# Expert weight tiles fetched expert by expert instead of up tiles first: a two-layer trunk with a mixture of experts on one Trainium2 core

## The chip, the cores and the metric

The kernel runs on one core of one Trainium2 chip. The metric is the device time of one execution in microseconds (us). Three runs of the kernel before took 1284.86 to 1287.16 us, median 1286.85 us.

## What is computed

A decoder trunk of two residual layers on 256 tokens of width 1024, all in float32. Each layer has a mixer (stick-breaking attention beside a convolution module in layer 0, a pooling mixer in layer 1) and then a mixture of experts: 64 experts of hidden width 256, of which each token takes 8, and a shared expert. The change concerns the routed experts alone:

```python
def body(acc, blk):                       # one block of rows owned by one expert e
    tok_b, w_b, e = blk
    xb = xpad[tok_b]
    hb = jax.nn.silu(xb @ w1[e]) * (xb @ w3[e])
    yb = (hb @ w2[e]).astype(jnp.float32) * w_b[:, None]
    return acc.at[tok_b].add(yb), None

def moe_ffn(h, w_router, bias, w1, w3, w2, s1, s3, s2):
    idx, wts = route(xf, w_router, bias)
    routed = routed_experts(xf, idx, wts, w1, w3, w2)
    shared = (jax.nn.silu(xf @ s1) * (xf @ s3)) @ s2
    return (shared.astype(jnp.float32) + routed).astype(h.dtype).reshape(B, S, D)
```

w1 and w3 of one expert are 1024 x 256, w2 is 256 x 1024: three matrices of 1 MB each (1,048,576 bytes), 64 experts, two layers.

## The kernel before

**The weights' way.** All large weights pass through one buffer in SBUF, `ring`, with 15 slots of 1 MB. SP issues every transfer into it, one after another in program order; before each it waits on a semaphore until the slot's last reader is done. In the expert phase the 15 slots are five cells of three slots: slot 0 and 1 of a cell hold an expert's w1 and w3 (its two up tiles), slot 2 holds its w2 (its down tile). Expert number n of the order goes to cell n mod 5.

**Groups.** The experts are sorted by their token counts, and 60 of them are worked off in 28 groups of 1, 2 or 4 experts that share the 128 rows of a step (`group_columns`, L43 to L53). Groups 0 and 1 have two experts each. Then come wide groups (one expert, 128 rows) and narrow groups (four experts, 32 rows each) by turns: groups 2, 4, ..., 14 are wide, groups 3, 5, ..., 13 are narrow. Groups 15 to 26 have two experts each, group 27 has one. The last four experts run in a loop behind them (`run_up`, `run_down`). A narrow and a wide group together are five experts, so a narrow group always uses the cells of the narrow group before it, and a wide group the cell of the wide group before it.

**What PE does in a group** (`group`, L1545 to L1574): `up` waits for the landing of all up tiles of the group's experts, then multiplies (L1347) and, with its last matmul, signals `up_filled`. Then come gather matmuls for the next group (L1330), the scatter of the group before (L1392), transposes, and `down`, which waits for all down tiles of the group and multiplies (L1380); its last matmul signals `down_filled`. Then the next group's `up` follows.

**What SP does for a group** (`load_group`, L438 to L455): it reads the group's expert numbers from a table that the core has computed (L444), and issues the group's tiles. For an expert from number 5 on it waits, for an up tile, until `up_filled` of the group that used the cell last, for a down tile until `down_filled` of that group:

```python
owner = EXPERTS[n - CELLS][0]
sp.wait_ge(main[l].up_filled if kind < 2 else main[l].down_filled, owner + 1)
```

Here `kind` 0 and 1 are the up tiles and 2 is the down tile. The order before: all up tiles of the group's experts, then all down tiles. The call itself is `load_expert` (L432 to L436, the DMA on L434).

Of the kernel before, what the change touches and what calls it, by code (L numbers as in the profile page):

```python
# [39 lines left out]
CELLS = 5  # L40
# [51 lines left out]
def trunk(nc, x_d, vec_d, ada_w, ada_b, ev_w_in, ev_w_out, od_w_in, od_w_grp, od_w_out,  # L92
          w_router, moe_bias, w1, w3, w2, s1, s3, s2, final_g, out_d):
    with ExitStack() as ctx:
# [3 lines left out]
        def sem(name):  # L98
            return ctx.enter_context(nc.semaphore(name))
# [105 lines left out]
        landed = [sem(f"landed{s}") for s in range(NSLOT + SIDE)]  # L205
# [98 lines left out]
        main = [Flow(f"main{l}", l) for l in range(2)]  # L304
# [5 lines left out]
        EXPERTS = [(g, j) for g in range(NG) for j in range(len(COLUMNS[g]))]  # L310
        FIRST = [EXPERTS.index((g, 0)) for g in range(NG)]
# [59 lines left out]
        for l, units in enumerate((even_units, odd_units)):  # L371
# [3 lines left out]
            for n, (g, j) in enumerate(EXPERTS):  # L375
                for i in range(3):
                    s = 3 * (n % CELLS) + i
# [6 lines left out]
        def unit_source(unit):  # L384
            kind, l, i = unit
            if kind == "ada":
                g, k = i
                row = ada_w[l].rearrange("(p k) (s n) -> p k s n", k=KD, n=D)[:, k]
                return (row[:, 0:2], row[:, 2:6:3], row[:, 3:5])[g]
            if kind == "in":  # L390
                name, hk = i
                w, c = (ev_w_in if l == 0 else od_w_in), SECTION_COL[name]
                return w.rearrange("(p k) n -> p k n", k=KD)[:, hk * 4:hk * 4 + 4, c:c + 512]
            if kind == "out":
                w = ev_w_out if l == 0 else od_w_out
                return w.rearrange("(i r p) n -> i p r n", r=2, p=P)[i]
            if kind == "grp":
                return od_w_grp.rearrange("g (r p) n -> p (g r) n", p=P)
            return (s1, s3, s2)[i][l].rearrange("(p k) n -> p (k n)", p=P)

        def slot_view(s, rows):
            return ring[:, s, :].rearrange("p (k n) -> p k n", k=rows)
# [13 lines left out]
        @block.sync  # L416
        def _(sp):
            sp.dma_start(x[:], x_d.rearrange("(c p) d -> p c d", p=P)).then_inc(x_landed, 16)

            last_trips = []  # L420

            def wait_occupant(who):

                if who == "run up":
                    sp.wait_ge(main[0].up_filled, last_trips[0] + NG)
                elif who == "run down":
                    sp.wait_ge(main[0].down_filled, last_trips[0] + NG)
                elif who is not None:
                    sp.wait_ge(*who)


            def load_expert(l, s, i, e, landing):  # L432

                sp.dma_start(ring[:, s, :],  # L434
                             (w1, w3, w2)[i][l, bass.ds(e, 1)].rearrange("o (p k) n -> p (o k n)", p=P)
                             ).then_inc(landing, 16)  # L436

            def load_group(l, g, prev):  # L438

                cols = COLUMNS[g]  # L440
                if g < FIXED // 2:
                    who = cols
                else:
                    who = [sp.value_load(ctl[0:1, TAB_O + c:TAB_O + c + 1], min_val=0, max_val=E - 1) for c in cols]  # L444
                for kinds in ((0, 1), (2,)):
                    for j in range(len(cols)):
                        n = FIRST[g] + j
                        for kind in kinds:
                            s = 3 * (n % CELLS) + kind
                            if n < CELLS:  # L450
                                wait_occupant(prev[s])
                            else:
                                owner = EXPERTS[n - CELLS][0]
                                sp.wait_ge(main[l].up_filled if kind < 2 else main[l].down_filled, owner + 1)
                            load_expert(l, s, kind, who[j], landed[s])  # L455

            def load(rows):
                for unit, s, who in rows:
                    wait_occupant(who)
                    kind = unit[0]  # L460
                    if kind == "ada":
                        dst = ring[:, s, :].rearrange("p (s n) -> p s n", s=2)
                    elif kind == "shared":
                        dst = ring[:, s, :]
                    else:
                        dst = slot_view(s, {"in": 4, "out": 2, "grp": KD}[kind])
                    sp.dma_start(dst, unit_source(unit)).then_inc(landed[s], 16)

            for l in range(2):
                load(schedule[l][:-1])  # L470
                prev = schedule[l][-1]
                for g in range(FIXED // 2):
                    load_group(l, g, prev)
                if l == 0:
                    sp.wait_ge(logits_filled, 1)
                    sp.dma_start(wr[:].rearrange("p k e -> p (k e)"),
                                 w_router[1].rearrange("(p k) e -> p (k e)", k=KD)).then_inc(router_landed, 16)
                else:
                    sp.wait_ge(x_added, 3 * TC)
                    sp.dma_start(gates[:, 0, :], final_g[0].partition_broadcast(P)).then_inc(final_landed, 16)  # L480
                sp.wait_ge(order_ready, l + 1)
                for g in range(FIXED // 2, NG):
                    load_group(l, g, prev)

                sp.wait_ge(ctl_ready, l + 1)
                trips = sp.value_load(ctl[0:1, 0:1], min_val=1, max_val=TRIPS - 2)
                last_trips.append(trips)
                with sp.Fori(0, trips) as i:
                    who = []
                    for j in range(RUN):  # L490
                        c = sp.value_load(ctl[0:1, bass.ds(i * RUN + (TAB_C + j), 1)], min_val=0, max_val=E)
                        who.append(sp.value_load(ctl[0:1, bass.ds(c + TAB_O, 1)], min_val=0, max_val=E - 1))
                    for j in range(RUN):
                        sp.wait_ge(run_up_free[l][j], i + 1)
                        for n in range(2):
                            load_expert(l, 3 * RUN_CELL[j] + n, n, who[j], run_up_landed[l])
                    for j in range(RUN):
                        sp.wait_ge(run_down_free[l][j], i + 1)
                        load_expert(l, 3 * RUN_CELL[j] + 2, 2, who[j], run_down_landed[l])
            sp.wait_ge(stored, 16 * 2 * TC)  # L500
# [1262 lines left out]
```

## Time and profile before

| | |
|---|---|
| median of 3 runs | 1286.85 us (1284.86 to 1287.16) |
| the profiled execution: time | 1286.71 us |
| its span, first to last instruction | 1284.7 us |
| mean granted TensorE clock, share of full | 0.968 |
| PE busy | 1194.7 us, 93% of the span |
| DVE, ACT busy | 363.3 us (28%), 319.4 us (25%) |
| read from HBM | 485.70 MB, mean 379 GB/s over the span |
| expert tiles (`ring<-in_moe_w`) | 384 transfers of 1024 KB, median 18.5 us from issue to landing |

Busy times of the engines overlap. PE busy is no measure of the work that is done: matmuls at a low granted clock count as busy too. The time from issue to landing contains the wait behind transfers that were issued earlier. The expert phases run from about 224 to 688 us (layer 0) and from about 806 to 1270 us (layer 1).

### The profile page before, as it was taken

The page shows a single profiled execution, that of the slowest core. Times are in us where ns is not written, and L with a number is a line of the kernel's source. Part 1 is how long each engine was busy: PE and PEld are TensorE (multiplying, and loading weights), DVE is VectorE, ACT ScalarE, POOL GpSimd, SP SyncE. Part 2 cuts the span into 40 slices and gives each one's busy share as a digit, 9 for nine tenths or more (in the row PEclk, how much of TensorE's full clock was granted, in tenths as well). Part 3 has the DMA queues.
Part 4 walks back from the last instruction along what each step waited for, and adds up shares of the span by engine and source line. Part 5 has one row for each costly group of instructions (what it writes and reads, how often), then busy time and mean ns, then how long its engine had stood idle before and what let it go on. Part 6 is the DMA issues. An engine that isn't in the chain of part 4 may idle for free.

```text
span 1284.7 us, 16205 instructions
## 1 busy us (share of the span) xinstructions
PE 1194.7 (93%) x6220; PEld 635.2 (49%) x6220; DVE 363.3 (28%) x1140; ACT 319.4 (25%) x570; POOL 10.0 (1%) x44
## 2 busy tenths in 40 slices
PE   5999899999788899999999999999788999999996
PEld 1866447455343444455455747455334444444553
DVE  0495236222112212222124427122112212222124
ACT  1124422222212222222223212222112212222223
POOL 2000000000000000000000000000000000000000
PEclk8899999999888999999999999999889989999998
DMA  9998729899999999999999586699999999999994
GB/s 366 394 416 364 298 80 416 341 391 421 422 421 420 422 420 421 420 421 421 421 422 400 236 331 248 244 392 421 421 422 420 422 420 421 421 420 421 421 421 169
DMA packets 77533, 487.82 MB, mean 380 GB/s; under 512 B 7816, under 2 KB 8968, under 8 KB 23440
## 3 DMA queue, kind: packets, MB, share of 16 engines
q1 hardware_dynamic: 76288, 485.26, 92.1%
q10 hardware_dynamic: 1168, 1.52, 0.3%
q8 instruction: 50, 0.82, 0.3%
q14 instruction: 27, 0.22, 0.0%
HBM read 485.70 MB, written 1.05 MB: 379 GB/s over the span
## 4 chain that ended last, share of the span: by engine, by line
PE 71%; DMA 22%; SPq 3%; DVE 2%; ACT 1%; issue 1%; DVEq 0%; ACTq 0%
PE PS L1347 26%; DMA ring<-in_moe_w 18%; PE PS L1380 10%; PE PS L1296 7%; PE PS L1330 6%; PE PS L1392 5%; PE PS L1317 4%; PE PS L1257 3%; SPq L434 2%; DMA ring<-in_ada_w 2%; PE PS L1475 2%; DMA ring<-in_od_w_in 1%; PE PS L1537 1%; PE PS L1422 1%; PE PS L1405 1%
## 5 line engine op out<-in xcount | busy, mean ns | idle before, releaser
L1347 PE MATMUL PS<-ring,xg 128*32 128x512 f32 (+2 forms) x928 | 206.6, 633 | 26.0 <-DMA ring<-in_moe_w 25.9
L1347 PE MATMUL PS<-ring,xn 128*64 128x512 f32 (+2 forms) x992 | 206.6, 632 | 24.4 <-DMA ring<-in_moe_w 24.4
L1380 PE MATMUL PS<-ring,hidT 128*64 128x512 f32 (+2 forms) x960 | 203.7, 596 | 1.4 <-DVE hidT L1049 1.4
L1347 PEld LDWEIGHTS PS<-ring,xg 128*32 128x32 f32 (+2 forms) x928 | 71.0, 141 | 159.2 <-issue 159.2
L1347 PEld LDWEIGHTS PS<-ring,xn 128*64 128x64 f32 (+2 forms) x992 | 69.2, 137 | 158.8 <-issue 157.3
L1054 DVE SCALAR_TENSOR_TENSOR yl<-PS,wslot,yh 128x1024 fp32r<-128x1024 f32 x58 | 74.4, 1283 | 227.2 <-ACT yh L713 227.2
L1046 DVE TENSOR_TENSOR hid<-PS,hid 128x256 f32<-128x256 f32 x58 | 24.6, 425 | 365.6 <-ACT hid L703 365.6
L1330 PE MATMUL PS<-hot,xh 128*128 128x256 f32 x448 | 126.4, 315 | 1.3 <-ACT xg L689 1.3
L703 ACT ACTIVATE hid<-PS 128x256 f32<-128x256 f32 x58 | 22.3, 385 | 410.3 <-PE PS L1347 399.2
L1380 PEld LDWEIGHTS PS<-ring,hidT 128*64 128x64 f32 (+2 forms) x960 | 64.0, 133 | 99.5 <-issue 92.5
L1330 PE MATMUL PS<-hot,xl 128*128 128x256 f32 x448 | 111.4, 282 | 0.0
L1330 PEld LDWEIGHTS PS<-hot,xh 128*128 128x128 f32 x448 | 84.8, 189 | 37.6 <-issue 35.5
L713 ACT ACTIVATE yh<-PS,wslot 128x1024 fp32r<-128x1024 f32 x58 | 64.6, 1114 | 154.5 <-PE PS L1380 146.1
L1296 PE MATMUL PS<-hT,ring 128*128 128x256 f32 x384 | 87.9, 390 | 1.8 <-ACT hT L609 1.6
L1392 PE MATMUL PS<-yl,hotT 128*128 128x512 f32 x224 | 89.3, 399 | 0.0
L1392 PE MATMUL PS<-yh,hotT 128*128 128x512 f32 x224 | 88.4, 395 | 0.0
L1330 PEld LDWEIGHTS PS<-hot,xl 128*128 128x128 f32 x448 | 85.3, 190 | 4.8 <-issue 4.8
L1296 PEld LDWEIGHTS PS<-hT,ring 128*128 128x128 f32 x384 | 74.1, 195 | 16.9 <-issue 6.5
L689 ACT ACTIVATE xn<-PS,shf,scl 128x256 f32<-128x256 f32 x112 | 57.2, 561 | 46.8 <-PE PS L1330 46.8
L689 ACT ACTIVATE xg<-PS,shf,scl 128x256 f32<-128x256 f32 x112 | 57.2, 561 | 38.1 <-PE PS L1330 38.1
L1257 PE MATMUL PS<-ring,condr 128*32 128x512 f32 x384 | 50.5, 646 | 14.8 <-DMA ring<-in_ada_w 14.8
L1049 DVE COPY hidT<-PS 128x256 f32<-128x256 f32 x58 | 24.6, 424 | 130.3 <-PE PS L1357 130.3
(247 smaller groups left out, 933.5 us busy)
## 6 DMA issues: line engine op xcount, KB each, us to landing
ring<-in_moe_w SPq DMA_DIRECT2D x384, 1024.0 KB, 18.5
ring<-in_ada_w SPq DMA_DIRECT2D x48, 1024.0 KB, 13.0
ring<-in_ev_w_in SPq DMA_DIRECT2D x10, 1024.0 KB, 15.9
ring<-in_sh_w SPq DMA_DIRECT2D x6, 1024.0 KB, 14.4
ring<-in_ev_w_out SPq DMA_DIRECT2D x4, 1024.0 KB, 11.7
ring<-in_od_w_in SPq DMA_DIRECT2D x4, 1024.0 KB, 16.9
ring<-in_od_w_out SPq DMA_DIRECT2D x4, 1024.0 KB, 13.9
x<-in_x SPq DMA_DIRECT2D x1, 1024.0 KB, 5.5
```

Source lines behind the costliest of these rows:

```text
L434: sp.dma_start(ring[:, s, :], (w1, w3, w2)[i][l, bass.ds(e, 1)].rearrange("o (p k) n -> p (o k n)", p=P)).then_inc(landing, 16)
L689: ins = nc.scalar.activation(xg[gp][:, k, :], PS[:, 7, (k % 2) * GW:(k % 2 + 1) * GW], ACT.Identity, scale=scl[:, 1, k:k + 1], bias=shf[:, ...
L713: nc.scalar.activation(yh[:].rearrange("p (b n) -> p b n", b=2), PS[:, 4:6, :], ACT.Copy, scale=wslot[:, 0:1]).then_inc(f.y_high, 1)
L1054: V.scalar_tensor_tensor(out=yl[:].rearrange("p (b n) -> p b n", b=2), in0=PS[:, 4:6, :], scalar=wslot[:, 0:1], in1=yh[:].bitcast(F32).rea ...
L1257: ins = M(PS[32 * j:32 * j + 32, ADA_BANK[l, g], :], condr[:, k, :], cols, start=(k == 0), stop=(k == KD - 1))
L1296: ins = M(piece_bank(i), w[:, sub * P:(sub + 1) * P], hT[:, k, :], start=(m == 0), stop=(m == KD - 1))
L1317: ins = M(PS[:, 2 * c + h, :], mixT[:, kk, c * P:(c + 1) * P], wv[:, r, h * 512:(h + 1) * 512], start=(kk == 0), stop=(kk == KD - 1))
L1330: ins = M(PS[:, 7, o:o + GW], half[:, c, k, :], hot[:, gp, c, :], start=(n == 0), stop=(n == 3))
L1347: ins = M(PS[o:o + rows, 6, :], xg[gp][:, k, first_slot + o:first_slot + o + rows], w13[:, :, k, :], start=(k == 0), stop=(k == KD - 1))
L1380: ins = M(PS[o:o + rows, 4 + h, :], hidT[:, m, o:o + rows], slot_view(slots[2][0], 2)[:, m, h * 512:(h + 1) * 512], start=(m == 0), stop=( ...
L1392: ins = M(PS[:, 2 * c + h, :], hotT[:, c, 0:P], part[:, h * 512:(h + 1) * 512], start=False, stop=False, skip_group_check=True)
L1475: ins = M(PS[:, 5 - j, m * HB:(m + 1) * HB], wv[:, k, m::2], hT[:, k, :], start=(k == 0), stop=(k == KD - 1))
```

## The change

In `load_group` the loop over kinds moves inside the loop over experts. For each expert of the group SP now issues the two up tiles and then the down tile, each behind the same wait as before. Nothing else is changed; lines behind L445 move up by one.

```diff
-                for kinds in ((0, 1), (2,)):
-                    for j in range(len(cols)):
-                        n = FIRST[g] + j
-                        for kind in kinds:
-                            s = 3 * (n % CELLS) + kind
-                            if n < CELLS:
-                                wait_occupant(prev[s])
-                            else:
-                                owner = EXPERTS[n - CELLS][0]
-                                sp.wait_ge(main[l].up_filled if kind < 2 else main[l].down_filled, owner + 1)
-                            load_expert(l, s, kind, who[j], landed[s])
+                for j in range(len(cols)):
+                    n = FIRST[g] + j
+                    for kind in range(3):
+                        s = 3 * (n % CELLS) + kind
+                        if n < CELLS:
+                            wait_occupant(prev[s])
+                        else:
+                            owner = EXPERTS[n - CELLS][0]
+                            sp.wait_ge(main[l].up_filled if kind < 2 else main[l].down_filled, owner + 1)
+                        load_expert(l, s, kind, who[j], landed[s])
```

SP's instructions for narrow group 5 of layer 0, from the second of its four experts on, in the kernel before. `in_moe_w1` and `in_moe_w3` are the up tiles, `in_moe_w2` is the down tile, an ISA row computes an address, and `x4` stands for four such rows; `main0_up_filled` and `main0_down_filled` are the semaphores above, of layer 0.

```order
L434 ISA [waits main0_up_filled]
L434 DMA ring<-in_moe_w1 128x2048
L434 DMA ring<-in_moe_w3 128x2048 [waits main0_up_filled]
L434 ISA [waits main0_up_filled]
L434 DMA ring<-in_moe_w1 128x2048
L434 DMA ring<-in_moe_w3 128x2048 [waits main0_up_filled]
L434 ISA [waits main0_up_filled]
L434 DMA ring<-in_moe_w1 128x2048
L434 DMA ring<-in_moe_w3 128x2048 [waits main0_up_filled]
L434 DMA ring<-in_moe_w2 128x2048 [waits main0_down_filled] x4
```

The same group in the changed kernel, its first two experts:

```order
L434 ISA [waits main0_up_filled]
L434 DMA ring<-in_moe_w1 128x2048
L434 DMA ring<-in_moe_w3 128x2048 [waits main0_up_filled]
L434 DMA ring<-in_moe_w2 128x2048 [waits main0_down_filled]
L434 ISA [waits main0_up_filled]
L434 DMA ring<-in_moe_w1 128x2048
L434 DMA ring<-in_moe_w3 128x2048 [waits main0_up_filled]
L434 DMA ring<-in_moe_w2 128x2048 [waits main0_down_filled]
```

The wait for `main0_down_filled` now stands ahead of the up tiles of the second, third and fourth expert; before, it stood behind all of them.

SP's instructions for one of the later groups of two experts in layer 0, before:

```order
L434 ISA [waits main0_up_filled]
L434 DMA ring<-in_moe_w1 128x2048
L434 DMA ring<-in_moe_w3 128x2048 [waits main0_up_filled]
L434 ISA [waits main0_up_filled]
L434 DMA ring<-in_moe_w1 128x2048
L434 DMA ring<-in_moe_w3 128x2048 [waits main0_up_filled]
L434 DMA ring<-in_moe_w2 128x2048 [waits main0_down_filled] x2
```

In the changed kernel such a group reads like the eight rows of two experts above: the first expert's down tile has moved ahead of the second expert's up tiles. In these groups the two experts' cells were used last by two different groups, the first expert's by the older one.

## Rows read from the trace of the kernel before

**Rows 1.** The page, part 2: GB/s moved in 40 equal slices of the span.

```profile
GB/s 366 394 416 364 298 80 416 341 391 421 422 421 420 422 420 421 420 421 421 421 422 400 236 331 248 244 392 421 421 422 420 422 420 421 421 420 421 421 421 169
```

**Rows 2.** Waits, whole span: engine line, awaited, us in total, times, longest.

```profile
PE PS L1347 <- DMA ring<-in_moe_w: 50.3, 10, 7.6
```

**Rows 3.** Waits of SP's queue, whole span, same columns.

```profile
SPq L434 <- PE PS L1347: 299.3, 51, 14.3
SPq L434 <- PE PS L1380: 242.4, 46, 6.6
```

**Rows 4.** Chain of waits, longest pieces: start us, us, what (x64: narrow up step).

```profile
267.96 7.05 PE PS L1347 x64
278.88 19.82 DMA ring<-in_moe_w
298.83 7.11 PE PS L1347 x64
...
336.35 8.63 PE PS L1347 x64
...
410.85 8.92 PE PS L1347 x64
423.35 24.65 DMA ring<-in_moe_w
448.13 9.02 PE PS L1347 x64
...
479.84 7.02 PE PS L1347 x32
...
849.89 7.05 PE PS L1347 x64
...
880.84 7.11 PE PS L1347 x64
...
1030.33 9.75 PE PS L1347 x64
```

**Rows 5.** Windows: stretch, us, engines' busy us, PEclk, DMA share, GB/s.

```profile
410.85:448.13 37.28, 31.59 (x176) 15.68 (x177) 6.70 (x23) 7.85 (x14) 0.00 (x0) 0.91 1.01 421
509.73:524.61 14.88, 14.88 (x79) 7.29 (x76) 3.32 (x11) 3.92 (x7) 0.00 (x0) 1.00 1.01 421
405.10:410.85 5.75, 0.00 (x1) 0.03 (x2) 1.28 (x1) 1.11 (x1) 0.00 (x0) 0.73 1.01 417
410.85:414.55 3.70, 3.70 (x20) 1.09 (x24) 0.00 (x0) 0.00 (x0) 0.00 (x0) 0.50 1.02 423
239.00:254.00 15.00, 15.00 (x76) 7.34 (x73) 3.85 (x15) 4.08 (x8) 0.00 (x0) 1.00 0.79 315
```

**Rows 6.** Timeline of PE, 405 to 429 us: start, us, instruction; group 11's steps.

```profile
410.85 8.88 PE L1347 MATMUL PS<-ring,xg 128*32 128x512 f32 x64 [5.79 <-DMA ring<-in_moe_w]
...
424.08 3.64 PE L1380 MATMUL PS<-ring,hidT 128*32 128x512 f32 x32
```

**Rows 7.** Line L434 in 419.5 to 424, then 424 to 428: issues, landings.

```profile
L434 SPq DMA_DIRECT2D ring<-in_moe_w x8: 332/356/382, 419.9 to 423.3; - x8
...
DMA to landing us min/median/max: 10.7/17.6/24.6
...
L434 SPq DMA_DIRECT2D ring<-in_moe_w x1: 333/333/333, 427.8 to 427.8; - x1
...
DMA to landing us min/median/max: 22.7/22.7/22.7
```

**Rows 8.** Line L434 in 275 to 279, then 245 to 247, same columns.

```profile
L434 SPq DMA_DIRECT2D ring<-in_moe_w x8: 332/354/628, 275.2 to 278.9; - x8
...
DMA to landing us min/median/max: 4.9/13.0/19.8
...
L434 SPq DMA_DIRECT2D ring<-in_moe_w x4: 332/357/686, 245.4 to 246.9; - x4
...
DMA to landing us min/median/max: 4.9/7.9/10.9
```

**Rows 9.** Line L434 in 457 to 459, same columns.

```profile
L434 SPq DMA_DIRECT2D ring<-in_moe_w x4: 333/354/379, 457.4 to 458.8; - x4
...
DMA to landing us min/median/max: 10.5/13.5/16.5
```

## The prediction

> **What bounds the kernel now.** I read the page first. Its GB/s line [rows 1] shows two long plateaus at 420 to 422 GB/s, one in each layer: the expert phases. Any order of the same transfers costs time only if it breaks such a plateau. The waits by engine [rows 2] say what PE waits for there: weight tiles before the up matmuls (L1347), 10 times, 50.3 us in all, five in each layer. PE does not wait for a down tile anywhere near as long; such a wait is not among the rows of that view. SP, which issues every tile in the order in which the program is written, waits for PE [rows 3]: 299.3 us for up steps to end (a slot for an up tile is free), 242.4 us for down steps (a slot for a down tile). Those waits cost nothing now, because tiles that were issued earlier are still landing.
>
> The chain of waits [rows 4] shows where the ten waits are: narrow groups 5, 7, 9, 11 and 13. Their up steps begin at 298.83, 336.35, then every 37.3 us up to 448.13, and in layer 1 from 880.84 to 1030.33. Between them the chain is "DMA, then up step", nothing else. One narrow group and one wide group are 15 tiles, and the stretch of one such pair, 37.28 us, has the DMA engines at full share and 421 GB/s [rows 5]: a tile takes 37.28/15 = 2.485 us. So this part is bound by the transfers' rate. In the later groups of two experts, PE is busy for 14.88 of 14.88 us and the DMA is full as well (6 x 2.485 = 14.9) [rows 5]: nothing that is lost earlier can be won back there.
>
> **How the queue survives now.** Take narrow group 11. Its up step runs from 410.85 to 419.73 and its down step ends at 427.72 [rows 6]. At 419.9 SP issues eight up tiles in a row; the first lands 10.7 us later, at 430.6, so the tile ahead of it lands at 428.1: a backlog of 8.4 us when the slots come free [rows 7]. The first down tile is issued at 427.8, right when the down step has freed its slot [rows 7], with eight tiles still ahead of it (it lands 22.7 us later). The 8 us between the end of up and the end of down are covered by the up tiles.
>
> **The change, part by part.** The number of tiles, bytes, address computations and table reads is the same, and PE, DVE, ACT and POOL keep their order; what moves is SP's order within a group.
>
> *Groups 0 to 4.* Their up steps follow one another without waiting for a tile now. The first down tile of group 3 goes out when group 0's down step ends, with the queue otherwise idle, and the eighth up tile lands a few us earlier than group 3 wants it. I cost this at nothing; PE's own work is the cover.
>
> *Narrow groups 5 to 13, five in each layer: the cost.* Now SP issues two up tiles, then waits for the previous narrow group's down step, and the other six up tiles queue behind that wait. The cycle from one narrow up step's end to the next one's start is:
> - 8.05 us until the down step has ended and the first down tile is issued (419.73 to 427.8) [rows 6, 7];
> - 4.9 us until that tile lands, which is what a tile takes when nothing is ahead of it [rows 8]. That nothing is ahead follows: when the up step starts, only one down tile and the wide group's three tiles (9.9 us) are left in the queue; the up step takes 9, and the two new up tiles are 5 us more, less than 12.95;
> - 8 more tiles up to the last up tile: 8 x 2.485 = 19.9 us;
> - 0.13 us from landing to PE's start (423.35 + 24.65 to 448.13) [rows 4];
> - an unknown: after an idle queue a tile often comes late. Eight tiles issued from 275.2 on end at 298.70 (278.88 + 19.82) [rows 4, 8], where 4.9 + 7 x 2.485 would give 297.5: 1.2 us more. Four tiles from 245.4 on show none: 246.9 + 10.9 is 245.4 + 4.9 + 3 x 2.485 [rows 8]. Bounds 0 and 1.2; I take 0.9, since the longer run is nearer to the nine tiles here.
>
> Sum 33.9 us. By the Trainium skill's page "DMA: Bandwidth & Descriptors" (section on the anatomy of one DMA, a fit for the gpsimd path), a transfer takes 2.0 us plus its bytes at 436 GB/s, 4.4 us for 1 MB; by its figures the sum would be about 32.8 and the whole loss some 11 us smaller. This queue's own rows (4.9 and 2.485) speak for the larger one, and I use them.
>
> The up step itself is slow after an idle stretch: after 5.75 us without matmuls the granted clock is 0.50, that is 1.2 GHz, from 410.85 to 414.55 [rows 5], and the step takes 8.92 where those at full clock take 7.05 [rows 4]. The eight slowed ones run from 8.63 to 9.75 [rows 4]; mean 9.2. PE's idle stretch now grows to 33.9 - 8.0 - 14.9 = 11 us, so all five per layer are slowed, group 5 with them (now 7.11). How long the clock stays low after 11 us no row shows: I take 9.2, with 8.63 and 9.75 as ends.
>
> A cycle is then 33.9 + 9.2 = 43.1 us against 37.3.
> - Layer 0: group 3's up step ends at 275.01 [rows 4]; group 5 starts at 308.9 instead of 298.83 (+10.1); four cycles take 172.4 instead of 149.3 (+23.1); group 13's up step 9.2 instead of 9.02 (+0.2): +33.4 us.
> - Layer 1: from 856.94, group 5 at 890.8 instead of 880.84 (+10.0); 172.4 instead of 149.5 (+22.9); 9.2 instead of 9.75 (-0.55): +32.4 us.
>
> *Wide groups and down tiles.* A wide group's tiles go out after the fourth down tile and land within 10 us of the narrow up step's start; PE wants them 17 us after it. The last down tile lands 2.5 us after that start and is wanted 13 us after it. Cover enough: nothing.
>
> *Groups of two experts.* The first down tile now stands ahead of the second expert's up tiles. For group 15 those land at 12.95 + 2 x 2.485 = 17.9 us after group 13's up step ends, and are wanted after 8 + 14.9 = 22.9: 5 us to spare. Now it is 4.5: the last of four tiles issued at 458.8 lands 16.5 later, at 475.3, for 479.84 [rows 9, 4]. Later down tiles wait for an older group than the up tiles behind them do, so SP is not held up. Nothing.
>
> Sum: +65.8 us on the profiled execution's 1286.7 us (the median of the runs shown is 0.1 higher): **1352 us**. With both unknowns at their low ends the cycle is 32.97 + 8.63 = 41.6 and the loss 51 us; at their high ends 34.2 + 9.75 = 43.9 and 74 us.
>
> **Rivals.**
> - *The wait stays hidden.* If the backlog at the end of a narrow up step were 5.5 us or more (12.95 less three tiles), the queue would not run dry and the pair would stay at 37.3 us: 1287 us. For it: the backlog is 8.4 now. Against: of that, the four down tiles have moved ahead of the up step's start, and 9.9 - 9 leaves under 1 us.
> - *Faster.* While group 1 runs (239 to 254) the DMA has a share of only 0.79 [rows 5]: 3.2 us idle per layer. An early down tile fills that gap. If the narrow groups then stay bound by the rate as above, and each thus starts that much earlier, two layers give 6 us: 1280 us. It decides only above the same 5.5 us of backlog, and group 5's up tiles still wait for group 3's up step.
> - *Slower by more.* If 11 us of idling keeps the clock at 1.2 GHz through the whole up step, it takes 14.1 us instead of 9.2: ten times 4.9, 1401 us. For it: the low stretch grew with nothing the rows explain (8.63 to 9.75). Against: the clock rose within the step every time.
> - *Partly given back later*, half of it: 1319 us. Against: PE and DMA are both full in the later groups.
>
> **How the numbers follow.** The forecast has 0.86, hidden 0.03, faster 0.02, slower by more 0.05, given back 0.04. The range reaches from the low-end sum to the high-end sum with a few us for tiles that come late elsewhere: 1335 to 1365. A measurement of this kernel tells 0.2% (2.6 us) from no change; beyond that, faster is 0.02, within it 0.03, slower 0.95.
>
> **What would show it.** Right: up steps of groups 5 to 13 some 43 us apart; PE waits of about 11 us before each; the DMA under full share in each pair (37.3/43.1, about 0.87) and full again from group 16 on; SP's first down tile of a narrow group issued 0.05 us after a down step's end and landing 4.9 us later; groups of two experts still 14.88 us apart. Wrong: pairs still 37.3 us apart, a backlog at the end of a narrow up step, or PE waits in the groups of two.

## The result, and the profile after

The changed kernel takes 1346.55 us (median of 4 runs, 1346.13 to 1347.78) against 1286.3 us for the kernel before (4 runs, 1284.86 to 1287.16): ratio 1.0472, 95% interval 1.0460 to 1.0485. It is 60 us slower. The forecast was 1352 us, with a range from 1335 to 1365. The profiled execution took 1346.13 us, 59.4 us more than the profiled execution before; its span is 1344.2 us.

PE's waits for expert tiles, in the view of waits over the whole span (engine and line, what it waited for, us in total, times, longest), now read:

```profile
PE PS L1346 <- DMA ring<-in_moe_w: 107.2, 10, 11.5
```

They answer to [rows 2]: ten waits as before, twice as long, 10.7 us each. Beside them PE's busy time has grown by 3.0 us, from 1194.7 to 1197.7 on the page. SP's waits for down steps have grown from 242.4 us [rows 3] to 335.1:

```profile
SPq L434 <- PE PS L1379: 335.1, 50, 7.0
```

In the chain of waits after the change (start us, us, what; x64 is a narrow up step, x32 on L1379 a narrow down step) the narrow groups of layer 0 and then of layer 1 stand like this:

```profile
268.10 7.00 PE PS L1346 x64
...
308.15 9.09 PE PS L1346 x64
318.39 1.87 PE PS L1391 x8
321.66 3.62 PE PS L1379 x32
329.81 20.62 DMA ring<-in_moe_w
350.56 8.37 PE PS L1346 x64
...
393.14 9.27 PE PS L1346 x64
...
436.03 10.00 PE PS L1346 x64
...
480.06 8.48 PE PS L1346 x64
...
881.86 7.00 PE PS L1346 x64
...
922.48 9.13 PE PS L1346 x64
...
964.66 8.52 PE PS L1346 x64
...
1006.16 9.95 PE PS L1346 x64
...
1049.68 8.68 PE PS L1346 x64
...
1091.28 8.36 PE PS L1346 x64
```

Against [rows 4]: group 5 starts at 308.15 instead of 298.83, and the four pairs up to group 13 take 171.9 us in layer 0 (480.06 less 308.15) and 168.8 in layer 1, instead of 149.3 and 149.5. A down step now stands in the chain of every pair, which it did not before: 308.15 + 9.09 is the end of group 5's up step, 325.28 the end of its down step, and only then does the chain go on to the tiles.

SP's line of DMA issues between 325 and 330 us, right after that down step (issues with first and last start; then the time from issue to landing):

```profile
L434 SPq DMA_DIRECT2D ring<-in_moe_w x9: 333/363/573, 325.3 to 329.8; - x9
...
DMA to landing us min/median/max: 5.1/12.7/20.6
```

The first down tile of group 7 is issued at 325.3, the moment the down step of group 5 has freed its slot, and the eight tiles behind it follow within 4.5 us. It lands 5.1 us later, the time of a tile with nothing ahead of it; in the rows before the change a first down tile (that of group 13) landed 22.7 us after its issue [rows 7], behind eight others. The windows after the change (stretch, length, busy us of PE, PEld, DVE, ACT and POOL, granted clock, DMA share, GB/s) show the hole:

```profile
317.31:325.29 7.98, 7.98 (x61) 4.86 (x62) 2.87 (x16) 2.81 (x6) 0.00 (x0) 1.00 0.72 265
325.29:330.40 5.11, 5.11 (x12) 2.26 (x13) 1.28 (x1) 1.11 (x1) 0.00 (x0) 1.00 0.79 287
330.40:350.56 20.16, 9.56 (x41) 5.99 (x40) 2.82 (x8) 3.91 (x7) 0.00 (x0) 0.81 1.01 425
350.56:393.14 42.58, 31.09 (x177) 15.61 (x178) 6.97 (x25) 7.84 (x14) 0.00 (x0) 0.86 0.94 378
582.18:597.05 14.87, 14.87 (x79) 7.29 (x80) 3.32 (x13) 3.92 (x7) 0.00 (x0) 1.00 1.02 423
```

While SP waits (317.31 to 325.29) and until the first tile lands, the DMA moves 265 and 287 GB/s instead of 421 [rows 5]; then it is full again, and PE waits for it. Over a pair that makes 378 GB/s in 42.58 us. The last row is a pair of down and up in the groups of two experts: 14.87 us, PE busy all the time and the DMA full, as before.

### The profile page after: what moved, and what is told of

Same layout as the page of the kernel before. It is cut to its first block, busy times and chain, and to the rows that moved or that the text cites. A ratio compares the mean times of both kernels' runs of the same rounds, so it can differ in the third digit from the quotient of the medians.

```text
span 1344.2 us, 16205 instructions
## 1 busy us (share of the span) xinstructions
PE 1197.7 (89%) x6220; PEld 636.5 (47%) x6220; DVE 363.5 (27%) x1140; ACT 319.0 (24%) x570; POOL 9.9 (1%) x44
## 4 chain that ended last, share of the span: by engine, by line
PE 75%; DMA 17%; SPq 3%; DVE 2%; ACT 1%; issue 1%; DVEq 0%; ACTq 0%
PE PS L1346 25%; DMA ring<-in_moe_w 15%; PE PS L1379 12%; PE PS L1329 7%; PE PS L1295 6%; PE PS L1391 6%; PE PS L1316 4%; SPq L434 3%; PE PS L1256 3%; DMA ring<-in_ada_w 2%; PE PS L1474 2%; PE PS L1536 1%; PE PS L1421 1%; PE PS L1404 1%; PE PS L1356 1%
## 5 line engine op out<-in xcount | busy, mean ns | idle before, releaser
L1346 PE MATMUL PS<-ring,xn 128*64 128x512 f32 (+2 forms) x992 | 209.8, 646 | 64.5 <-DMA ring<-in_moe_w 64.5
L1379 PE MATMUL PS<-ring,hidT 128*64 128x512 f32 (+2 forms) x960 | 203.7, 596 | 1.4 <-DVE hidT L1048 1.4
L1379 PEld LDWEIGHTS PS<-ring,hidT 128*64 128x64 f32 (+2 forms) x960 | 64.0, 133 | 99.5 <-issue 92.5
```

The source lines that it names most:

```text
L1346: ins = M(PS[o:o + rows, 6, :], xg[gp][:, k, first_slot + o:first_slot + o + rows], w13[:, :, k, :], start=(k == 0), stop=(k == KD - 1))
L1379: ins = M(PS[o:o + rows, 4 + h, :], hidT[:, m, o:o + rows], slot_view(slots[2][0], 2)[:, m, h * 512:(h + 1) * 512], start=(m == 0), stop=( ...
```

## Experiments

Two other theories stood against the one of the prediction (call it the backlog theory: the wait costs what the tiles left in the queue don't cover). *The wait alone*: the up tiles that stand behind the down tile's wait make the loss, in proportion to their number. *The order alone*: the down tiles that land ahead of the last up tile make it. In the experiments `load_group` goes through a list of (expert, kind) pairs; only that list differs, or a wait is added, and in all but the first of them the groups of two keep the order of before. `u0` below means both up tiles of the group's first expert, `d0` its down tile. Times stand beside 1286.3 us for the kernel before (1286.32 for the first four versions, 1286.19 for the last two).

**Which groups.** The new order everywhere but in the narrow groups:

```diff
+                order = [(j, kind) for j in range(len(cols)) for kind in range(3)]
+                if len(cols) == 4:
+                    order = [(j, kind) for kinds in ((0, 1), (2,)) for j in range(len(cols)) for kind in kinds]
```

> The new order in every group but the narrow ones; the narrow groups (3, 5, ..., 13) keep all up tiles ahead of all down tiles. Backlog theory (a narrow group's down tile waits for the down step of the narrow group before it, the up tiles behind it queue up on SP, and too few tiles are left in the queue to cover that wait): the whole loss sits in the narrow groups, so 1286 us, within 3 us of the kernel before. If the groups of two experts carried part of it (24 of them over both layers), each microsecond of PE wait per group would show as 24 us: between 1290 and 1340 us.

Measured: 1285.67 us, ratio 0.9994 (0.9984 to 1.0003). The whole loss sits in the 12 narrow groups; in the groups of two experts the new order costs nothing.

**The wait without the order.** The order of before (`order` lists all up tiles, then all down tiles), and the wait of the change added to the narrow groups:

```diff
                 for j, kind in order:
                     n = FIRST[g] + j
+                    if len(cols) == 4 and (j, kind) == (1, 0):
+                        sp.wait_ge(main[l].down_filled, EXPERTS[FIRST[g] - CELLS][0] + 1)
```

> The order of before, and in the narrow groups alone the wait of the change added: SP waits for the previous narrow group's down step after the first two up tiles; no tile is moved. Backlog theory: once the pairs are bound by the rate, 8.4 us of backlog and the two new up tiles (5 us) just cover the 12.95 us to the next landing, so only group 5 of each layer starts late (its queue is empty at that time), by about 9 to 10 us: 1306 us (1300 to 1312). Theory that the wait alone makes the loss, by the up tiles that stand behind it (six, as in the change): 1346 us. Theory that the order alone makes it, by the down tiles that land ahead of the last up tile (none): 1286 us.

Measured: 1292.55 us, ratio 1.0047 (1.0030 to 1.0064). The same wait at the same place, with six up tiles behind it, costs 6 us instead of 60: the wait alone is not the cause. From the second pair on, the pairs run at the old pace. From the chain and the windows of this version:

```profile
267.90 7.00 PE PS L1348 x64
...
300.61 8.77 PE PS L1348 x64
339.17 8.82 PE PS L1348 x64
376.37 9.00 PE PS L1348 x64
413.68 9.11 PE PS L1348 x64
450.94 9.25 PE PS L1348 x64
```

```profile
413.68:450.94 37.26, 31.83 (x176) 15.67 (x177) 6.71 (x23) 7.85 (x14) 0.00 (x0) 0.91 1.01 421
430.84:435.75 4.91, 4.91 (x12) 2.26 (x13) 1.28 (x1) 1.11 (x1) 0.00 (x0) 1.00 1.01 422
```

37.26 us a pair, 421 GB/s, and 422 in the 4.9 us behind the wait, which a lone tile would need to land: in this pair the queue does not run dry. The time lies below the 1300 to 1312 us expected, by a slip in the expectation: group 5's delay was put at 9 to 10 us, where the theory's own sum is 8.05 + 4.9 + 5 x 2.485 + 0.13 = 25.5 us after group 3's up step instead of 23.9, so 1.6 us. From the chain it is 300.61 less 274.90, 25.7. Put right, the sum gives 3.2 us for both layers, half of the 6.2 measured. In the trace group 5 is late by 1.9 and 2.7 us, and the four pairs behind it lose 1.0 in layer 0 and nothing in layer 1, 5.7 us in all.

**The order with most of the wait gone.** Two versions move the wait further back. By pairs, u0 u1 d0 d1 u2 u3 d2 d3:

```diff
+                if len(cols) == 4:
+                    order = [(0, 0), (0, 1), (1, 0), (1, 1), (0, 2), (1, 2), (2, 0), (2, 1), (3, 0), (3, 1), (2, 2), (3, 2)]
```

> Narrow groups alone changed: the up tiles of experts one and two, their two down tiles, the up tiles of three and four, their two down tiles. Backlog theory: five tiles (12.4 us) are left when the up step starts, 3.4 us when it ends, and four new up tiles make 13.3 us, enough for 12.95; only group 5 of each layer is late, by 4 to 5 us: 1296 us (1290 to 1300). Wait alone, by up tiles behind the wait (four instead of six): about 1326 us. Order alone, by down tiles ahead of the last up tile (two instead of three): about 1326 us.

Measured: 1299.44 us, ratio 1.0106 (1.0089 to 1.0123), as the backlog theory has it; both others wanted some 1326. In the trace, too, it is group 5 that is late: it starts 29.0 and 28.9 us after the end of group 3's up step, 5.1 and 5.0 us later than before. The order alone falls here: two of three down tiles stand ahead of the last up tile, and 13 us are lost instead of 40.

With the wait last, u0 u1 u2 d0 d1 d2 u3 d3:

```diff
+                if len(cols) == 4:
+                    order = [(0, 0), (0, 1), (1, 0), (1, 1), (2, 0), (2, 1), (0, 2), (1, 2), (2, 2), (3, 0), (3, 1), (3, 2)]
```

> Narrow groups alone changed: the up tiles of the first three experts, their three down tiles, then the fourth expert's up tiles and its down tile. The last up tile is the eleventh of twelve as in the change, but only two up tiles stand behind the wait. Backlog theory: under 1 us of backlog at the end of an up step, a gap of 1 to 2 us until the first new tile lands, none at the wait: a cycle of 4.9 + 10 x 2.485 + 0.13 + 9 = 38.9 us instead of 37.3, group 5 late by 6: about 1312 to 1317 us. Wait alone, by up tiles behind it (two instead of six): about 1306 us. Order alone, by down tiles ahead of the last up tile (three, as in the change): 1346 us.

Measured: 1325.17 us, ratio 1.0299 (1.0280 to 1.0317). That is above the 1312 to 1317 us of the backlog theory and far from 1306 and 1346. Its chain:

```profile
305.04 9.38 PE PS L1348 x64
345.09 9.83 PE PS L1348 x64
386.06 9.83 PE PS L1348 x64
427.26 9.71 PE PS L1348 x64
467.84 9.90 PE PS L1348 x64
```

A pair takes 40.7 us (467.84 less 305.04, by four) instead of the 38.9 expected: up steps of 9.7 us where 9 were put in, and 31.0 us from one up step's end to the next one's start where 29.9 were. Of the second, 0.2 us is the time from the up step's end to the first issue (419.73 to 419.9 in [rows 6, 7]), which the expectation left out; the other 0.9 is as much as the prediction put in for tiles that come late, and this expectation put in nothing. So it is the size of terms that was off, and the experiment tells less than it might have: 1325 us comes from the theory only with the up step's length taken from the run itself, and why it is 9.7 here and 9.0 in the change stays open.

**How many tiles are left in the queue.** Two versions with the wait where the change has it, after u0, and the last up tile ahead of its place there. First u0 d0 u1 u2 u3 d1 d2 d3, where it is the ninth tile:

```diff
+                if len(cols) == 4:
+                    order = [(0, 0), (0, 1), (0, 2), (1, 0), (1, 1), (2, 0), (2, 1), (3, 0), (3, 1), (1, 2), (2, 2), (3, 2)]
```

> Narrow groups alone changed: the first expert's up tiles and down tile, the up tiles of the other three, their down tiles. The wait stands where the change has it (after two up tiles, six behind it), but the last up tile is only the ninth. Backlog theory: six tiles (14.9 us) are left when the up step starts, 5.9 us when it ends, just over the 5.5 us that cover the wait; group 5 of each layer starts 8.05 + 4.9 + 6 x 2.485 + 0.13 = 28.0 us after group 3's up step instead of 23.9, later pairs at 37.3 to 38 us: 1298 us (1294 to 1306). Wait alone, by up tiles behind it: 1346 us. Order alone, by down tiles ahead of the last up tile (one of three): 1306 us.

Measured: 1301.34 us, ratio 1.0115 (1.0098 to 1.0132). Then u0 d0 u1 u2 d1 u3 d2 d3, where it is the tenth:

```diff
+                if len(cols) == 4:
+                    order = [(0, 0), (0, 1), (0, 2), (1, 0), (1, 1), (2, 0), (2, 1), (1, 2), (3, 0), (3, 1), (2, 2), (3, 2)]
```

> Narrow groups alone changed: up and down tiles of expert one, up tiles of two and three, down tile of two, up tiles of four, the last two down tiles. The wait is early as in the change, the last up tile is the tenth, as in the version by pairs, which took 1299 us. Backlog theory: 12.4 us left when the up step starts, 3 us when it ends, under the 5.5 us: the queue runs dry in each pair; cycle 8.05 + 4.9 + 7 x 2.485 + 0.13 + 0.9 + 9.2 = 40.6 us instead of 37.3, group 5 late by 6.6: 1325 us (1317 to 1333). If only the place of the last up tile counted, it would take 1299 us like the version by pairs; if only the up tiles behind the wait counted, 1346 us.

Measured: 1323.41 us, ratio 1.0291 (1.0273 to 1.0308). Both lie within 3.5 us of the backlog theory's figures. The wait alone wanted 1346 for both and falls, and so does the place of the last up tile alone, which wanted 1299 for the second. The times of these two do not rule out the order alone: at the 20 us for each down tile that it had so far it would make 1306 and 1326. It falls by the two versions above (1326 and 1346 wanted, 1299 and 1325 measured). What tells the two theories apart here is the queue. One pair of each in the windows, of the first and then of the second; the second row of each is the 4.9 us behind the wait:

```profile
379.93:418.28 38.35, 32.12 (x176) 15.81 (x177) 6.97 (x25) 7.85 (x14) 0.00 (x0) 0.90 1.01 416
397.39:402.30 4.91, 4.91 (x12) 2.26 (x13) 1.28 (x1) 1.11 (x1) 0.00 (x0) 1.00 0.95 364
```

```profile
386.31:427.01 40.70, 32.24 (x176) 15.84 (x177) 6.97 (x25) 7.83 (x14) 0.00 (x0) 0.88 0.95 385
403.88:408.79 4.91, 4.91 (x12) 2.27 (x13) 1.28 (x1) 1.11 (x1) 0.00 (x0) 1.00 0.81 280
```

Over all eight pairs from group 5 on, the DMA moves 415 to 425 GB/s in these 4.9 us with seven tiles left at the start of the up step (the wait alone), 312 to 422 with six, 280 to 294 with five and 279 to 289 with four (the change). With seven the queue stays full, with six it is at the edge, with five it runs dry in every pair. Side by side:

| version of the narrow groups | up tiles ahead of the wait | place of the last up tile | us |
|---|---|---|---|
| before | all eight | 8 | 1286 |
| wait alone | 2 | 8 | 1293 |
| first down tile early | 2 | 9 | 1301 |
| two down tiles early | 2 | 10 | 1323 |
| the change | 2 | 11 | 1347 |
| by pairs | 4 | 10 | 1299 |
| wait last | 6 | 11 | 1325 |

In rows two to five the wait is in one place and the queue gets shorter; from 8 to 9 the price is small, from there on more than 20 us for each tile. At place 10 the wait after four up tiles instead of two gives back 24 us, at place 11 the wait after six gives back 21. Neither column alone sets the time.

The change's order with its wait already met was not tried: it needs slots for down tiles beyond the 15 of the ring, which are all in use. No version here beats the kernel before; the one without the narrow groups equals it.

## Why the prediction was right

- *The place.* Right: groups 5 to 13, five in each layer. The version that spares the narrow groups loses nothing.
- *The mechanism.* Right: the first down tile's wait on SP, and the up tiles behind it in program order. By the Trainium skill's page "DMA: Bandwidth & Descriptors" (section on the anatomy of one DMA) a semaphore wait happens on the issuing sequencer before the DMA is dispatched; the issue at 325.3, right at the down step's end at 325.28, with eight more tiles directly behind it, agrees.
- *The wait of 8.05 us and the empty queue.* Right: 317.24 (end of up) to 325.29 (issue) is 8.05, and the tile landed after 5.1 us, with 4.9 put in. In eight of the ten cycles it took 4.9 to 5.1 us, in the other two 5.5 and 6.1. In all ten it landed 4.2 to 6.0 us behind the tile ahead of it, where 2.485 is a full queue.
- *From an up step's end to the next one's start, 33.9 us.* Measured, over all ten, 32.9 to 34.2, mean 33.4; the late tiles took 0.5 us a pair instead of 0.9. Over ten pairs that is some 4 us of the overestimate.
- *The slowed up step, 9.2 us.* Measured 8.36 to 10.00, mean 9.0. That is the other 2 us. Two of the ten (9.95 and 10.00) lie above the upper end of 9.75 that was taken from the rows before.
- *Wide groups, down tiles, groups of two at nothing.* Right: PE's ten waits for expert tiles are all there are.
- *The sum.* Layer 0: group 13's up step ends at 488.54 instead of 457.15, +31.4 us where 33.4 were forecast. Layer 1: it ends at 1099.64 instead of 1040.08, 59.6 later, of which 32.0 were brought along (the layer's group 3 starts at 881.86 instead of 849.89): +27.6 us where 32.4 were forecast. The larger part of the 6 us too much is in layer 1, whose pairs took 42.2 us on average instead of 43.1.
- *Rivals.* The wait did not stay hidden, nothing was given back later (14.87 us per group of two, as before), and the clock did not stay low through a whole up step. The threshold that the first rival was given, 5.5 us of backlog, is what the last two experiments stand on either side of: 5.9 us were left by the working of the one, 3 by that of the other. In the traces the last tile issued before an up step's end landed 5.2 to 7.6 us after it in the one and 2.7 to 4.9 in the other.
- *Two readings that were off.* The chain before holds more than "DMA, then up step": between the end of an up step (410.85 + 8.92) and the DMA piece at 423.35 [rows 4] stand 3.6 us of SP's issuing. The sum does not use it. And the DMA's share of a pair, put at about 0.87, reads 0.94 in the window above (378 of 421 GB/s are 0.90).

The fit for one transfer on that page of the Trainium skill (4.4 us for 1 MB) would, as an estimate, have made the loss 11 us smaller, 1341 us. That is as near to the measured time as the forecast is, but by the wrong row: the first tile behind the wait took 4.9 to 6.1 us in the ten cycles, and what brought the time below the forecast was the late tiles and the up steps.

## What to carry to other kernels

An engine that issues transfers in program order makes every tile wait for the latest release ahead of it, so issue in the order in which slots come free: here up slots some 8 us before down slots. Whether a wait in that line costs anything is a sum, not a rule: the backlog when it begins, plus what is issued ahead of it, against the wait plus one lone landing; the same wait cost 6 us with seven tiles in the queue at the start of the up step and 60 with four. Moving a tile that nobody waits for ahead of tiles that somebody waits for takes from that backlog even where it moves no byte more.

## What the runs showed of the hardware

Some tiles land later than the rate has it. In the change's pairs 0.5 us per pair are lost on average, against 2.485 us a tile, on the way from the first down tile to the last up tile; in the version with the wait last it was some 0.9 us. Of the 120 tiles issued between 300 and 455 and between 885 and 1035 us before the change, one landed 2.9 us after the tile ahead of it and no other more than 2.6. Of the 108 issued in the same stretches of the change, seven that had stood in the queue for 4 us or longer landed 3.05 to 3.92 us after the tile ahead. Three of the seven had stood there for 20 us, with other tiles landing all that time, so that the empty queue is what makes them late is not shown. How often it happens was not foreseen and stays open.

The granted clock after a longer idle stretch: before the narrow up step of 10.00 us PE was idle for 10.9 us, and the windows of the changed kernel show

```profile
436.03:440.00 3.97, 3.97 (x20) 1.10 (x24) 0.00 (x0) 0.00 (x0) 0.00 (x0) 0.50 1.01 421
440.00:443.00 3.00, 3.00 (x24) 0.86 (x20) 0.00 (x0) 0.00 (x0) 0.00 (x0) 0.67 1.03 423
443.00:446.03 3.03, 3.03 (x33) 0.74 (x21) 0.00 (x0) 0.00 (x0) 0.00 (x0) 1.00 0.45 184
```

1.2 GHz for the first 4 us and part of the next 3, then 2.4 GHz. With idle stretches twice as long as before (10 to 11.5 us instead of 4.9 to 7.6) the slowed steps still average 9.0 us against 9.2: the price of a slowed step did not grow with the length of the idling. The last row also shows the DMA running dry towards the end of the up step, 184 GB/s, before the wait has even begun.
